# The last two output tiles in token parts of 512, 384 and 128 columns in place of 512, 256 and 256

**Profile.** How to read it: one execution, slowest core, us unless ns; L and a number is a source line. 1 busy time by engine, 2 the same in 40 slices (tenths; PEclk the granted TensorE clock), 3 DMA queues, 4 the chain that set the end, 5 groups by cost and what they waited for, 6 DMA issues and landing times.

```text
span 1727.5 us, 21399 instructions
## 1 busy us (share of the span) xinstructions
PE 1705.1 (99%) x8156; PEld 1402.5 (81%) x8156; DVE 1251.5 (72%) x1603; ACT 808.3 (47%) x1090; POOL 355.5 (21%) x155
## 2 busy tenths in 40 slices
PE   7999999999999999999999999999999999999998
PEld 5888888878888788888888888877888888888787
DVE  6564677858899889999887679946476767676534
ACT  5332322245335555555554456423366566666522
POOL 3366565264100000000000000221321211211051
PEclk9999999999999999999999999999999999999999
DMA  5333222135411236555576334412311111102232
GB/s 186 110 110 110 86 86 85 35 119 171 139 64 60 86 107 209 202 177 192 176 257 217 110 109 168 163 55 73 110 43 37 37 38 36 49 22 76 80 134 98
DMA packets 72957, 190.99 MB, mean 111 GB/s; under 512 B 8992, under 2 KB 11424, under 8 KB 72864
## 3 DMA queue, kind: packets, MB, share of 16 engines
q1 hardware_dynamic: 53568, 138.76, 24.5%
q10 hardware_dynamic: 19296, 50.97, 7.9%
HBM read 139.89 MB, written 49.81 MB: 110 GB/s over the span
## 4 chain that ended last, share of the span: by engine, by line
PE 90%; DVE 5%; ACT 2%; issue 1%; DMA 1%; ACTq 0%; DVEq 0%
PE psum L871 21%; PE psum L1175 17%; PE psum L1206 9%; PE psum L910 7%; PE psum L1316 7%; PE psum L1343 5%; PE psum L1063 5%; PE psum L1243 4%; PE psum L1352 4%; PE psum L1332 3%; PE psum L892 1%; PE psum L1268 1%; PE psum L1452 1%; PE psum L924 1%; PE psum L1009 1%
## 5 line engine op out<-in xcount | busy, mean ns | idle before, releaser
L782 POOL TENSOR_TENSOR wl<-wstage,wh 128x1024 fp32r<-128x1024 f32 x64 | 165.4, 2585 | 792.3 <-ACT wh L1479 763.1
L777 POOL TENSOR_TENSOR wh<-wstage,ones 128x1024 fp32r<-128x1024 f32 x43 | 103.1, 2398 | 458.1 <-PE psum L1316 295.6
L871 PE MATMUL psum<-hh,wh 128*128 128x512 f32 x544 | 172.7, 399 | 0.0
L871 PE MATMUL psum<-hl,wh 128*128 128x512 f32 x544 | 167.8, 390 | 0.0
L871 PE MATMUL psum<-hh,wl 128*128 128x512 f32 x544 | 167.6, 389 | 0.0
L2403 DVE SCALAR_TENSOR_TENSOR cc<-uu,col,cc 128x1023 f32<-128x1023 f32 x88 | 113.0, 1284 | 16.8 <-ACT cc L1699 15.2
L2738 DVE TENSOR_TENSOR ptl<-psum,pth 128x512 fp32r<-128x512 f32 x128 | 82.5, 686 | 57.0 <-ACT pth L2006 56.9
L871 PEld LDWEIGHTS psum<-hh,wh 128*128 128x128 f32 x544 | 100.2, 188 | 24.8 <-issue 2.9
L871 PEld LDWEIGHTS psum<-hl,wh 128*128 128x128 f32 x544 | 102.1, 188 | 21.6
L871 PEld LDWEIGHTS psum<-hh,wl 128*128 128x128 f32 x544 | 102.1, 188 | 21.6
L2006 ACT ACTIVATE pth<-psum 128x1024 fp32r<-128x1024 f32 x64 | 65.3, 1021 | 80.4 <-PE psum L1332 80.4
(11 more groups left out here) (428 smaller groups left out, 4440.6 us busy)
## 6 DMA issues: line engine op xcount, KB each, us to landing
wstage<-w_units SPq DMA_DIRECT2D x116, 512.0 KB, 3.6
acts<-cc ACTq DMA_DIRECT2D x22, 512.0 KB, 2.6
yo<-w_units SPq DMA_DIRECT2D x22, 512.0 KB, 7.2
down_sums<-yo SPq DMA_DIRECT2D x22, 512.0 KB, 8.7
wstage<-down_sums SPq DMA_DIRECT2D x44, 256.0 KB, 2.7
wstage<-w_units SPq DMA_DIRECT2D x35, 256.0 KB, 2.9
mix<-spill ACTq DMA_DIRECT2D x12, 512.0 KB, 2.6
kq<-mix SPq DMA_DIRECT2D x16, 256.0 KB, 3.9
```

Source lines behind the costliest of these rows:

```text
L777: pool.tensor_tensor(high, stage(u), ones[:, :].unsqueeze(1).to_broadcast([P, 8, P]), ALU.mult).then_inc(w_high, 1)
L782: pool.tensor_tensor(low, stage(u), high.bitcast(F32), ALU.subtract).then_inc(w_split, 1)
L871: mm = pe.matmul(out[:, t], w[:, wslot, b, :], x[part][:, xk, t], start=start and n == 0, stop=stop and n == 2)
```

**Starting point.**

| | us |
|---|---|
| median of 3 runs | 1728.21 (1727.53 to 1728.27) |
| the profiled execution, its own time | 1729.34 |
| its span, first to last instruction | 1727.5 |
| PE busy in the span | 1705.1 (99%) |
| DVE busy | 1251.5 (72%) |
| ACT busy | 808.3 (47%) |
| POOL busy | 355.5 (21%) |

**Task.**

```python
def rms_norm(x, g):
    xf = x.astype(jnp.float32)
    y = xf * lax.rsqrt(jnp.mean(xf * xf, axis=-1, keepdims=True) + RMS_EPS)
    return (y * g.astype(jnp.float32)).astype(x.dtype)
...
    return (o * jax.nn.silu(gate)) @ w_out          # end of mla_mixer
...
    h = h + mixers[i % N_MIXERS](rms_norm(h, g), *params)
    return rms_norm(h, final_norm)
```

**Modification.** The boundary between parts 1 and 2 moves from column 768 to column 896. Part 1 becomes 384 columns (three blocks of 128 tokens), part 2 becomes 128 columns (one block). The four columns of the small tile stat that held two roots and two reciprocals for each of the parts are divided three and one. No instruction moves in any engine's order; the number of products stays, and their widths and the number of sums and spreads of each part follow PARTS and PART_BLOCKS.

```diff
-        PARTS = (slice(0, HT), slice(HT, 3 * HT // 2), slice(3 * HT // 2, T))
-        PART_BLOCKS = (4, 2, 2)
+        PARTS = (slice(0, HT), slice(HT, T - P), slice(T - P, T))
+        PART_BLOCKS = (4, 3, 1)
...
-            return (stat[:, 0, 0:4], stat[:, 1, 0:2], stat[:, 1, 2:4])[part]
+            return (stat[:, 0, 0:4], stat[:, 1, 0:3], stat[:, 1, 3:4])[part]
...
-            return (stat[:, 2, 0:4], stat[:, 3, 0:2], stat[:, 3, 2:4])[part]
+            return (stat[:, 2, 0:4], stat[:, 3, 0:3], stat[:, 3, 3:4])[part]
```

**Estimate beforehand.** PE's products and DVE's list were taken to reach the end together, with the store queues behind; DVE's addition +2.75, copy +2.1 after the shorter tail, last store +1.45, sum +1.5 us: 1729.7, forecast range 1729.0 to 1730.9, full range 1728.5 to 1735.0.

**Outcome.** The edit hardly moved the run time (+0.19%).

The changed kernel takes 1731.86 us, the median of 22 runs, against 1728.21 for 22 runs of the kernel before. The ratio of the runs is 1.0019, 95% interval [1.0013, 1.0026]: slower, by 3.65 us in the medians where +1.5 was forecast. The median lies inside the full range of 1728.5 to 1735.0, but above the 1729.0 to 1730.9 that the prediction gave for its own forecast.

What follows compares the result with a forecast made beforehand.

Steps and rivals of the forecast that it cites:

- The price of a 128-column product: PE, part 2's 48 matmuls: 0.101 us each, taken as the time to exchange weights; all widths together +1.65 us.
- Sums and spread: PE: part 1's third block puts six more records ahead of the last product, +0.61 us; the same number leaves the end.
- DVE's list: DVE's work between the two additions of part 2: 3.60 us, so tile 7's addition starts +2.75 us later.
- The lag behind PE: DVE's addition of tile 7 starts about 0.5 us after PE has its product ready for DVE.
- The tail: From tile 7's addition to the last copy, part 2: shorter additions, square, sums and spread, -0.64 us.
- The stores: SP's queue: no gap from POOL's third tile of part 1 to the end; last store starts +1.45 us later.
- narrow F32R products cost as much as plain F32: Part 2's 48 matmuls at 0.203 to 0.227 us each; end +5.6 to +6.7 us, 1733.8 to 1734.9; chance 0.38.
- threshold of 0.155 us: Price of a part 2 matmul from which the plain F32 rival decides, bringing +3.5 us, the bound for no change.
- weights are exchanged behind the columns: Part 2's matmuls at 0.067 us each, DVE's list the bound; end +0.7 us, 1728.9; chance 0.14.
- signs of being wrong: In the profile: part 2's products 0.2 us apart or two records each, or DVE waiting for PE at tile 7's addition.

Runs made afterwards that it cites:

- tile 7 wide: Changed kernel, but part 2's products of tile 7 are 256 columns wide again, tile 6's stay at 128; median 1731.48 us, ratio 1.0018.
- doubled stretch: Kernel before (parts 512, 256, 256) with each of part 2's 48 products split into two of 128 columns; median 1740.71 us, ratio 1.0066.

**Why the prediction was right, and what it left out.**

- *The price of a 128-column product*, forecast at 0.101 between bounds of 0.067 and 0.227: 0.111 at full clock, each a single record. The reading of the sums, spreads and transposes as a time to exchange weights is borne out by halving the weights. The term was 0.01 short a product, 48 x 0.01 = 0.5 us, and that is most of the 0.6 by which the last product comes later than forecast.
- *Sums and spread*: six more records ahead of the last product, 0.64 us for six of them (1714.69 to 1715.33), forecast 0.61.
- *DVE's list*: 1716.91 to 1720.49, 3.58 us, forecast 3.60; no idle time before the addition, as forecast. The lag behind PE was 0.2 and not 0.5 (PE's next matmul at 1720.06, plus 0.20, against 1720.49), since PE itself came later.
- *The tail*: from that addition to the last copy 2.14 in place of 3.05 us, -0.91; forecast -0.64. This gave back what PE's price took, so that the end came out at +1.6 with +1.5 forecast. That is partly luck, because the extra gain is the clock. Before, the last spread ran while the clock fell: its four records took 0.95 us, the four of part 1 at full clock 0.60. After, the clock stayed at 1.00 up to 1722.4 and the last spread took 0.49. So the step from the spread's start to the copy shrank by 0.44 us where 0.2 was forecast. From the kernel before, the spread of part 1 and the window of the last spread:

```profile
1716.46 0.60 PE L1434 MATMUL psum<-idn,stat 128*128 128x128 f32 x4
...
1721.00:1722.00 1.00, 0.91 (x4) 0.62 (x4) 0.29 (x2) 0.00 (x0) 0.00 (x0) 0.66 0.74 259
```

- *The stores*: SP issued without a gap from part 1 into part 2, as forecast; with two stores elsewhere the end comes about 0.25 us earlier (one execution each).
- *Rival "narrow F32R products cost as much as plain F32"* did not occur; it had been given 0.38. The trace shows single records 0.111 us apart. (Its threshold of 0.155 us is a little low by its own terms: 48 x 0.054 less 0.8 on top of 1.5 is +3.3, not +3.5.) *Rival "weights are exchanged behind the columns"* did not occur either.
- *The step that failed*: the price of a narrow product was taken as one number. The prediction read the granted clock of 1.00 in part 2 of the kernel before and carried it over to a part 2 with other products. There the clock may fall inside part 2, and each product behind the fall costs 0.214 in place of 0.111. In such an execution two of the prediction's own signs of being wrong show, products 0.2 us apart and DVE waiting for PE at the addition of tile 7 (1.15 us), and SP has a gap of 0.78 us between parts 1 and 2 (1727.45 to 1728.23). The eight runs of the changed kernel at 0.998 or 0.999 have a median of 1729.7, which is the forecast; the ten at 0.996 have 1733.2. Their mix, with four at 0.997, gives 1731.86; another mix gave 1730.49 when the same kernel was run again. That the median lies in the range is therefore partly luck: the upper side of the range was made for a rival that did not occur, at 4.1 to 5.2 us over the forecast, and the clock, which was not among the rivals, adds 3.5 us in a long execution.

The cause of the fall is shown as far as this: wide products in place of the narrow ones, which are slower one by one at full clock, end the early falls (0 of 11 runs); narrow products in the kernel before bring them into every run (4 of 4); a three-block sum is not needed for it. Not shown is whether the one-column sums among the narrow products have a part in it, nor why one execution of the changed kernel falls and another does not: the fall came near 1716.74 in the long one and only behind the last product, near 1722.5, in the short one, with the same work in front of it.

**What to carry to other kernels.**

Cutting a tile into narrower parts to shorten a tail is not free on the matrix engine: with a fresh 128 x 128 weight tile for each matmul of this type a product of 128 columns costs 0.111 us, and halving 256 columns saves 0.009 of 0.120 us, not half. And a stretch of such narrow products, here with one-column sums among them, can lose the clock though the engine shows as busy throughout; compare the runs' mean granted clock and their spread, not only one profile. A control that computes more (the wide products) can be the quickest way to tell the price of the work from the price of the clock.

**What the runs showed of the hardware that was not expected.**

- The granted clock fell from 1.00 to 0.50 while PE's records stood back to back (3.20 of 3.20 us busy). The Trainium skill, page "TensorE: Matmul & The Clock Gate", section "HAM oscillation — how this bites in real kernels", tells of pauses between bursts of matmuls; the trace shows the fall without a pause, behind narrow products 0.111 us apart and one-column sums.
- The price of a narrow product goes with the clock: 0.111 us at 1.00, 0.214 at 0.50. At 0.50 a product of 128 columns and one of 256 cost the same, 0.21 us each (tile 7 wide, 1718.78 to 1719.74).
- With tile 7 wide the clock came back to 1.00 near 1724.5, over 256-column products 0.21 us apart; over narrow ones it did not in any trace here, not even in the doubled stretch, where the clock stayed at 0.50 for the 13.5 us up to the last product.
